# Six modulation chunks of layer 1 held on chip during the output projection of layer 0, in place of three

## What was changed

`AHEAD` goes from 3 to 6. The homes of the chunks are, in order: the attention's bias buffer (`at_g`), ring place 5, ring place 0, and the three areas used before; chunks 6 and 7 take the homes of chunks 3 and 4. Each chunk has a semaphore of its own. Chunk 0 is loaded once the last scores that need the bias have been read, chunks 1 and 2 once the ring chunks 23 and 24 have been used, chunks 3 to 5 at the point where chunks 0 to 2 were loaded. Behind the projection SyncE waits until four chunks are used, loads chunk 6 and expert 0's weights, waits for the fifth, loads chunk 7 and goes on to expert 1. TensorE uses chunks 0 to 3 ahead of the last tile's transposes and chunk 4 between the router's matmul and the transposes of its logits.

```diff
-AHEAD = 3
+AHEAD = 6
...
-        ahead = [view(at_a, SLOT), view(at_a + SLOT, SLOT), view(at_c, SLOT)]
-        first = [view(at_ring + k * SLOT, SLOT) for k in range(RING)] + ahead[0:2]
+        ahead = [view(at_g, SLOT), view(at_ring + 5 * SLOT, SLOT), view(at_ring, SLOT),
+                 view(at_a, SLOT), view(at_a + SLOT, SLOT), view(at_c, SLOT)]
+        AHEAD_AT = [0, 1, 2, 3, 4, 5, 3, 4]
+        first = [view(at_ring + k * SLOT, SLOT) for k in range(RING)] + ahead[3:5]
...
-        ahead_in = [per_layer(f"ahead_in{s}", 16 * len(range(s, KD, AHEAD))) for s in range(AHEAD)]
+        ahead_in = [per_layer(f"ahead_in{k}", 16) for k in range(KD)]
...
                 def load_ahead(k):
 
-                    if k >= AHEAD:
-                        wait(sp, ahead_used.sem, ahead_used.at(l, k - AHEAD + 1))
-                    sp.dma_start(ahead[k % AHEAD], ada_rows(l + 1, k)).then_inc(ahead_in[k % AHEAD].sem, 16)
+                    sp.dma_start(ahead[AHEAD_AT[k]], ada_rows(l + 1, k)).then_inc(ahead_in[k].sem, 16)
 
                 if l + 1 < DEPTH:
+                    copied(sp, l, ("S", sum(kind == "na" for kind, _, _ in UNITS) - 1))
+                    load_ahead(0)
+                    used(sp, l, NCH - 6)
+                    load_ahead(1)
+                    used(sp, l, NCH - 5)
+                    load_ahead(2)
                     filled(sp, l, ("mlO", 1, 0))
                     copied(sp, l, *[("T", u) for u in range(len(UNITS) - 4, len(UNITS))])
-                    for k in range(AHEAD):
+                    for k in range(3, AHEAD):
                         load_ahead(k)
                 used(sp, l, NCH - 1)
                 if l + 1 < DEPTH:
-                    for k in range(AHEAD, 2 * AHEAD):
-                        load_ahead(k)
+                    wait(sp, ahead_used.sem, ahead_used.at(l, 4))
+                    load_ahead(6)
...
                     if l + 1 < DEPTH:
-                        for k in range(2 * AHEAD, KD):
-                            load_ahead(k)
+                        wait(sp, ahead_used.sem, ahead_used.at(l, 5))
+                        load_ahead(7)
...
-                        pe.wait_ge(ahead_in[k % AHEAD].sem, ahead_in[k % AHEAD].at(l, 16 * (k // AHEAD + 1)))
-                        w = ahead[k % AHEAD].rearrange("p (j n) -> p j n", j=4)
+                        pe.wait_ge(ahead_in[k].sem, ahead_in[k].at(l, 16))
+                        w = ahead[AHEAD_AT[k]].rearrange("p (j n) -> p j n", j=4)
...
-                modulation_ahead(0, 1, 2)
+                modulation_ahead(0, 1, 2, 3)
                 experts_input(TL)
...
-                modulation_ahead(3, 4)
+                modulation_ahead(4)
```

## What the kernel has to compute

```python
D_MODEL = 1024; DEPTH = 2; N_EXPERTS = 16; EXPERT_FF = 256
def ada_modulation(cond, w_ada, b_ada):
    m = jax.nn.silu(cond) @ w_ada + b_ada
    return [t[:, None, :] for t in jnp.split(m, 6, axis=-1)]

for l in range(DEPTH):
    sh1, sc1, g1, sh2, sc2, g2 = ada_modulation(c, w_ada[l], b_ada[l])
    mix = mixing_latent(modulate(xs, norm1[l], sh1, sc1), lw, ...)   # ends in  concat @ w_out
    xs = xs + g1 * mix
    xs = xs + g2 * moe_ffn(modulate(xs, norm2[l], sh2, sc2), w_router, b_router, w1[l], w3[l], w2[l])
```

## Where the time went without the edit

| what | value |
| --- | --- |
| time, median of 3 runs | 1350.03 us (1349.94 to 1350.52) |
| the profiled execution | 1350.32 us, span 1348.8 us |
| busy share of the span | PE 82%, DVE 34%, ACT 20%, POOL 21% |
| DMA over the span | 280.35 MB, mean 208 GB/s |
| the chain that ended last | PE 77%, DMA 6%, DVE 6%, issue 5%, POOL 3% |
| 345 to 405 us (output projection, layer 0) | PE busy 60.00 of 60.00 us, DMA 1 GB/s |
| 416 to 424 us | PE busy 3.99 of 8.00 us, DMA 334 GB/s |
| 414.07 us, chunks 0 to 2 of layer 1's modulation | 24 matmuls of 128x512, 2.79 us |
| one load of `w_ada`, or half a load of `w_13` | 1024 KB |

### Its profile

The page is one execution under the profiler, slowest core; times in us unless marked ns, Lnnn a source line. Parts: engine busy times, 40 slices in busy tenths (PEclk is TensorE's granted clock), DMA queues, the critical chain, the costliest instruction groups (busy, mean ns, idle before and its releaser), DMA issues.

```text
span 1348.8 us, 12934 instructions
## 1 busy us (share of the span) xinstructions
PE 1104.0 (82%) x4154; PEld 578.7 (43%) x4154; DVE 452.2 (34%) x1053; ACT 263.3 (20%) x592; POOL 279.5 (21%) x372
## 2 busy tenths in 40 slices
PE   3799999878995199999529999987999609999950
PEld 0355655545442044444215565554544304444420
DVE  0211222656224123333261112255712322333327
ACT  0221120435000011111132102133600101111113
POOL 1551000530121300000265200044101230000023
PEclk8699999999997599999859999999999758999985
DMA  9866111753206869999665732057300546999945
GB/s 331 337 213 228 65 47 35 281 202 95 91 0 221 341 222 362 367 367 372 252 221 150 297 101 78 32 205 269 104 0 0 212 193 216 366 361 369 370 143 198
DMA packets 61393, 280.35 MB, mean 208 GB/s; under 512 B 9264, under 2 KB 10416, under 8 KB 45472
## 3 DMA queue, kind: packets, MB, share of 16 engines
q1 hardware_dynamic: 31184, 183.00, 37.2%
q0 software_dynamic: 27856, 93.68, 19.0%
q10 hardware_dynamic: 2304, 3.04, 0.6%
HBM read 230.88 MB, written 51.21 MB: 209 GB/s over the span
## 4 chain that ended last, share of the span: by engine, by line
PE 77%; DMA 6%; DVE 6%; issue 5%; POOL 3%; SPq 1%; ACT 1%; POOLq 0%; DVEq 0%; ACTq 0%
PE ps L1251 17%; PE ps L1174 10%; PE ps L923 10%; PE ps L1270 8%; PE ps L977 5%; PE ps L970 5%; PE ps L1151 3%; PE ps L924 3%; PE ps L1240 2%; DMA arena<-in_w_n 2%; PE ps L932 2%; PE ps L1121 2%; PE ps L1131 2%; DMA expert_in<-arena,pos_i 1%; POOL expert_in L851 1%
## 5 line engine op out<-in xcount | busy, mean ns | idle before, releaser
L1251 PE MATMUL ps<-arena 128*128 128x512 f32 x512 | 230.2, 603 | 3.5 <-DVE arena L1889 3.5
L923 PE MATMUL ps<-arena 128*128 128x512 f32 x320 | 163.8, 593 | 0.0
L1251 PEld LDWEIGHTS ps<-arena 128*128 128x128 f32 x512 | 98.8, 194 | 128.3 <-issue 123.5
L1174 PE MATMUL ps<-arena 128*128 128x512 f32 x320 | 138.8, 593 | 2.6 <-issue 2.6
L1270 PE MATMUL ps<-arena 128*128 128x512 f32 x256 | 115.5, 594 | 3.4 <-issue 3.4
L1889 DVE COPY arena<-ps 128x512 f32<-128x512 f32 x32 | 22.1, 692 | 262.6 <-PE ps L1240 262.6
L924 PEld LDWEIGHTS ps<-arena 128*128 128x128 f32 x320 | 60.8, 190 | 76.5 <-issue 76.5
L1174 PEld LDWEIGHTS ps<-arena 128*128 128x128 f32 x320 | 60.2, 190 | 77.0 <-issue 77.0
L877 POOL DMA_DIRECT2D expert_out<-arena x32 | 17.2, 536 | 310.3 <-DVE arena L1910 299.7
L1240 PE MATMUL ps<-arena 128*128 128x128 f32 x256 | 35.0, 282 | 49.2 <-DMA arena<-expert_in 49.2
L977 PE MATMUL ps<-arena 128*128 128x512 f32 x160 | 70.3, 592 | 0.0
(11 more groups left out here) (255 smaller groups left out, 1412.3 us busy)
## 6 DMA issues: line engine op xcount, KB each, us to landing
arena<-in_w SPq DMA_DIRECT2D x96, 1024.0 KB, 8.7
arena<-in_w_ada SPq DMA_DIRECT2D x48, 1024.0 KB, 5.8
expert_out<-arena POOLq DMA_DIRECT2D x33, 512.0 KB, 7.7
expert_in<-arena POOLq DMA_DIRECT2D x2, 8192.0 KB, 24.6
arena<-expert_in POOLq DMA_DIRECT2D x32, 512.0 KB, 7.8
arena<-in_w_t SPq DMA_DIRECT2D x10, 1024.0 KB, 9.0
arena<-in_w_out SPq DMA_DIRECT2D x8, 1024.0 KB, 5.9
arena<-mod_rows POOLq DMA_DIRECT2D x16, 512.0 KB, 8.8
```

Source lines behind the costliest of these rows:

```text
L923: mm(out[:, 0:N_LAT], lhsT, rhs_of[:, 0:N_LAT], start=(k == 0), stop=(k == n - 1))
L1174: ins = mm(out[:, n * 512:(n + 1) * 512], yT[:, k, t * P:(t + 1) * P], w[k // 2][:, k % 2, n * 512:(n + 1) * 512], start=(k == 0), stop=(k ...
L1251: ins = mm(out, hsT[b][:, k, :], w[:, k, :], start=(k == 0), stop=(k == KD - 1))
```

## A guess before measuring

Layer 0's experts wait for the token scatter, which lands when the DMA queues are empty: 7.5 to 10 us of moved traffic less 2.5 us given back, net 5 to 7.5; 1350.0 - 6.7 = 1343.3 us, range 1340.5 to 1346.5.

## On the chip

About level: a run takes 0.47% less time than it did.

The changed kernel took 1344.31 us (median of six runs, 1343.07 to 1346.71) against 1350.51 us for the kernel before in the same comparison. The ratio is 0.9953, with a 95% interval of 0.9941 to 0.9965: faster by 4.7 to 8.0 us.

The account below looks back on a forecast made before the run.

Parts of the forecast that it names:

- The earlier routing: Behind layer 0's output projection: routing starts about 4.0 us earlier, but that alone doesn't set the end.
- Two sizes ahead of the burst: Behind layer 0's projection: routing about 4.0 us earlier; first load issued near 417.8 us, not 415.26.
- the size of the bytes: Burst behind layer 0's projection: three chunks, 3.15 MB, move to the idle stretch, 7.5 to 10 us at 312 to 419 GB/s.
- The 2.5 us given back: Start of the burst: the first load waits until chunk 3 is used, so about 2.5 us of gain are lost.
- the sum: At layer 0's scatter landing: moved bytes less the later start of the burst, net 5 to 7.5 us.
- The gain passes through whole: Expert loop behind the scatter: unchanged, so the whole gain reaches the kernel's time, 1350.0 - 6.7 = 1343.3 us.
- The way to the other side: First experts' weights, issued 2.5 us later, land after the scatter and hold the experts; near 1352 us; no separate chance given.

## Review

### Why the prediction was right

**Main cause.** The kernel became faster because three modulation chunks of 1 MB left the burst of DMA traffic behind the output projection for a time when the DMA engines were not full, and the experts can't start before the token scatter in that burst has landed. The last scatter landed at 461.5 us and not at 466.0, and the first expert started 4.4 us earlier. With 3 MB of idle loads put back into the burst, and routing as early as in the changed kernel, it landed at 468.6 us and the kernel took 1352.5 us, slower than before. With one chunk put back it landed at 465.1 us (1348.12 us). With 3 MB of expert weights issued from 408.68 us on, ahead of the wait for the fourth chunk, it landed at 454.8 us (1338.09 us).

**The earlier routing is not what sets the gain: right.** A kernel whose scatter was held back by one idle operation landed within 1 us of the changed one (461.0 against 461.5 us) and took 1345.4 us against 1344.31: with a full queue, a later issue only shortens the wait in it.

**Two sizes ahead of the burst: right at the full clock, which the changed kernel's trace did not have.** The prediction had the router's transposes start 4.0 us earlier, and the first load behind the projection issued near 417.8 us in place of 415.26. Measured were 2.2 us and 419.71. Executions are some tenths of a us apart at this place, so both are better counted from the router's first matmul, which in the kernel before is

```profile
412.36 1.92 PE ps L1197 x16
```

and starts at 412.54 in the changed kernel. The transposes then come after 12.98 us before and 10.62 us after the change, and the first load after 2.90 and 7.17 us. In two other kernels that do the same work at this place, the one with five chunks and the one with expert weights issued early, the transposes come after 8.93 us, 4.05 earlier than before, and the first modulation load after 5.5 us, which is 417.8 on the clock of before: just what was forecast. The difference is TensorE's clock. The router's 16 and the 32 modulation matmuls took 2.67 + 4.38 = 7.05 us in the changed kernel, with a granted clock of 0.70 from 412 to 416 us, and 1.92 + 3.43 = 5.35 us in the other two, with 1.00, the full 2.4 GHz. That is 1.7 us, and the prediction had put nothing down for it. Whether the kernel before has such executions too isn't known: its one trace has 1.00 there.

**The step that missed: the size of the bytes.** 3.15 MB at 312 to 419 GB/s were put at 7.5 to 10 us, and the 6.7 us of the forecast need 9.2 of them beside the 2.5 given back. The direct test, 3 MB put back with nothing else moved, gave 7.1 us. The slow end came from a stretch that was only in part full. The 312 GB/s are the mean from 452 to 468 us; its last 8 us in the kernel before are

```profile
460.00:464.00 4.00, 0.00 (x0) 0.00 (x0) 0.00 (x0) 0.00 (x0) 0.00 (x0) 0.50 0.89 366
464.00:468.00 4.00, 0.00 (x0) 0.00 (x0) 0.00 (x0) 0.00 (x0) 0.01 (x1) 0.50 0.10 40
```

in which the burst ended (the scatter landed at 466.0), and the 8 us ahead of them moved 423 and 419 GB/s. At 419 the bytes are 7.5 us.

**The 2.5 us given back: near in size, and by another way.** The start of the burst moved by 4.45 us and not by 2.5. The kernel with 3 MB put back and the kernel before have the same number of loads behind the projection; the first of them is issued 4.3 us later, and the last scatter lands 2.6 us later. So the net at the landing was 7.08 - 2.63 = 4.45 us and not 6.7, below the range of 5 to 7.5 that the sum gave. These are differences of single traces, and the two terms share the trace with 3 MB put back, so they add up to the net whatever its noise is. Nothing shows that the 1.7 us of the clock cost anything at the landing: with the full clock and five chunks the first load was issued 1.2 us earlier than in the changed kernel, but in both SyncE's queue moved its first packet only between 422 and 423 us, behind loads of GpSimd, and one more chunk cost 3.1 to 3.6 us, no less than a third of the 7.1. No run moved the start of the burst alone.

**The whole came out nearer than these steps deserve.** By the ratio the gain is 6.35 us (4.7 to 8.0), against 6.7 forecast, and this closeness is luck in part. In the two traces 4.4 of 6.9 us lie ahead of the first expert; the other 2.5 lie behind it, where the code is the same. Of these, 1.7 us are one group of 20 attention matmuls in layer 1, which took 6.21 us in the trace of before and 4.51 in the changed kernel's. In the kernel before, the chain of waits there reads:

```profile
980.15 6.21 PE ps L1151 x20
```

and in the changed kernel, where L1157 is the same line:

```profile
976.44 4.51 PE ps L1157 x20
```

The granted clock from 980 to 990 us was 0.83 before; after, it was 1.00 from 976 to 986 us, the stretch that answers to it. It can't be put down to the change: the kernel with the late scatter, whose layer 1 also began early, has 6.21 us in this place again. Over seven traces the stretch from the first expert's start to the end is 873.4 to 877.2 us long, with no order by where it starts (877.2 with a start at 466.9 us, 873.4 with one at 472.5). What stays open is how much of the timed 6.35 us is above the 4.4 of the landing: the interval begins at 4.7, and only one execution of each kernel was traced.

**The gain passes through whole: supported.** With 5.0 us of delay put between the landing and the first expert the ratio went from 0.9953 to 0.9990, which is 5.0 us; each has an interval of 0.0012, or 1.6 us, to either side. By the medians it was 5.8 us.

**The way to the other side did not come.** It was that the first experts' weights would land after the scatter and hold the experts. The expert loop began as before: the transposes followed the load of the token rows at once (the load ended at 467.38, they started at 467.51), and the time is 6 us below the kernel before and not 2 above it.

### What to carry to other kernels

Where a step can't start before a DMA at the end of a burst has landed, count the bytes that share the queues with it and the time at which the first of them is issued: here 3 MB cost 7.1 us, one chunk of 1 MB 3.1 to 3.6 us, and a later issue of the scatter itself almost nothing. Take the rate from a stretch in which the queues are full to its end. A load that is moved ahead is worth its bytes less what its new wait adds for everything behind it in the same issuing program, so look at which loads stand behind a wait that they don't need; 3 MB of expert weights that needed only free ring places gave another 6 to 7 us when they were issued ahead of it. And before crediting a trace's whole difference to a change, subtract at the point where the change ends: here a third of it lay in code that had not changed. Count a place in a trace from an event just ahead of it, and look at the granted clock there, before blaming a wait.

### What the runs showed of the hardware

- The loads of SyncE's queue and the scatter of GpSimd's share one capacity: with both under way the core moved 416 to 423 GB/s (440 to 452 us; 416 in the changed kernel, 419 before, 423 with one chunk or with three megabytes put back; 404 with the early expert weights), and the last scatter took 4.9 us in layer 1, which has no modulation traffic, and in layer 0 6.6, 11.9, 13.6, 16.6 and 19.2 us as more was queued. The Trainium skill, "DMA: Bandwidth & Descriptors", section "Issuing engines are not separate DMA queues", says that DMAs of all issuing engines run on the same 16 DMA engines and interleave; these traces agree.
- A full DMA share is not a full rate. With five chunks the share was 1.03 from 428 to 436 us at a mean of 296 GB/s, and 1.02 from 440 to 452 us at 423 GB/s. In the first stretch 263 of 580 packets were under 512 bytes, in the second 95 of 979. No run isolates this as the cause.
- Which queue issues first can hold back the other. With GpSimd's loads issued first, the load that SyncE issued at 419.71 moved its first packet after 422 us; in the kernel before, SyncE's first load was issued at 415.26, ahead of GpSimd's, and moved data before 417 us.
- TensorE's clock fell to its lower level for some microseconds in some executions and not in others, at the same place in the program and after the same 3.41 us of idleness behind the projection. From 412 to 416 us the granted clock was 0.59 to 0.70 in four traces and 1.00 in the three others. The 32 modulation matmuls took 4.38 us in the changed kernel, 4.27 to 4.62 with the late scatter, the delay and the refilled burst, and 3.43 with five chunks and with the early expert weights. The Trainium skill, "TensorE: Matmul & The Clock Gate", section "What's actually happening", says that the window in which the chip watches the activity runs freely and doesn't start with the kernel, so that where the clock changes varies between runs. The traces fit that, but no run here isolates it.
- Such a fall delays what waits behind TensorE by as much: here 1.7 us for the router's transposes and for the issue of the first load of the burst.
